# Eight units of table preparation moved out of the input projection, and one wait of VectorE left out, in a two-layer hybrid backbone step

## The edit

Three edits, in numbers per layer:

- In `project`, blocks 0 to 11 keep two pieces each, blocks 12 to 19 get one. That is 32 in place of 40.
- `attention` turns 2 pieces between the values' transposes and the scores (`IN_OPENING`). `rwkv` turns 2 ahead of its first matmul and 2 behind its value transposes (`IN_KEYS`, twice). That is 6 of the 8.
- The other 2 have no new place in the code. 112 pieces are gone at the start of `scoring`, so query blocks 14 and 15 get one each where they had none.
- VectorE no longer waits for `k_stored` ahead of L710. SyncE still waits for both stores at the end of its own list.

```
-IN_PROJECT, IN_SCORES, ... = 2, 2, 1, 1, 2, 2, 1, 1, 1
+IN_OPENING, IN_KEYS, IN_SCORES, ... = 2, 2, 2, 1, 1, 2, 2, 1, 1, 1
+BLOCKS_WITH_TWO = 12
...
+def in_project(n):
+    return 2 if n < BLOCKS_WITH_TWO else 1
...
 project, ScalarE:
                     nc.scalar.copy(pT[:, 2 * m, :], bank[b][:, 0:TOK]).then_inc(free[b], 1)
-                    rows_act(c, act, IN_PROJECT)
+                    rows_act(c, act, in_project(2 * m))
                     if m + 2 < N_PIN:
                         split_high(c, s, act, AT_IN, m + 2, ws, at("proj", 2 * m + 1))
-                    rows_act(c, act, IN_PROJECT)
+                    rows_act(c, act, in_project(2 * m + 1))
 project, TensorE:
-                    rows_pe(c, pe, IN_PROJECT)
+                    rows_pe(c, pe, in_project(n))
 attention, ScalarE (behind the copy of the turned values) and TensorE (ahead of the wait for that copy):
+                rows_act(c, act, IN_OPENING)
+                rows_pe(c, pe, IN_OPENING)
 attention, VectorE:
                 dve.wait_ge(tables_in, 16 * 8)
-                dve.wait_ge(S["k_stored"], 32)
                 nc.vector.tensor_copy(kctx[:, :], pT[:, KB, 0:P])
 rwkv, ScalarE (behind tanh and sigmoid; behind exps(0)):
+                rows_act(c, act, IN_KEYS)
...
+                rows_act(c, act, IN_KEYS)
 rwkv, TensorE (behind the wait for the tables; behind the value transposes):
+                rows_pe(c, pe, IN_KEYS)
...
+                rows_pe(c, pe, IN_KEYS)
```

More of the change, by code:

```diff
@@ L35 @@
 BUFS = 9
-IN_PROJECT, IN_SCORES, IN_VALUES, IN_GRAMS, IN_LEVEL, IN_CHUNKS, IN_SCAN, IN_OUT, IN_Q = 2, 2, 1, 1, 2, 2, 1, 1, 1
+IN_OPENING, IN_KEYS, IN_SCORES, IN_VALUES, IN_GRAMS, IN_LEVEL, IN_CHUNKS, IN_SCAN, IN_OUT, IN_Q = 2, 2, 2, 1, 1, 2, 2, 1, 1, 1
+BLOCKS_WITH_TWO = 12
 SLOTS = 4
```

## The program it belongs to

```
h = x * (1 + scale1) + shift1
p = h @ w_in                                  # project: 1024 -> 2560 features, 20 blocks of 128
att = attention over the own window and the context, rotated queries and keys, softmax
rw  = rwkv7 scan in both directions (chunks of 64 tokens)
cvo = short convolution
x = LayerNorm(ALPHA * x + gate1 * (concat(att, rw, cvo) @ w_out))
h = x * (1 + scale2) + shift2
q = h @ wq ; scores against 2 x 128 keys per head ; top 16 of each half ; top 16 of the sums
act = gelu(sum_d u_tab[e] * h) ;  out = sum over experts e of (g * act) * v_tab[e]
x = LayerNorm(ALPHA * x + gate2 * out)
```

## Where the time went without the edit

| Stage of layer 0 | from, us | to, us | pieces turned in it |
|---|---|---|---|
| begin (both norms, modulation) | 0 | 104.2 | 0 |
| project | 104.2 | 278.7 | 40 |
| attention | 278.7 | 381.7 | 18 |
| rwkv | 381.7 | about 640 | 48 |
| output | about 640 | about 742 | 8 |
| scoring | about 742 | 849.1 | 14 |
| experts and finish | 849.1 | about 1937 | 0 |

### Its profile

How to read it: one execution, slowest core, us unless ns; L and a number is a source line. 1 busy time by engine, 2 the same in 40 slices (tenths; PEclk the granted TensorE clock), 3 DMA queues, 4 the chain that set the end, 5 groups by cost and what they waited for, 6 DMA issues and landing times. The chain is left out here.

```text
span 3725.0 us, 36147 instructions
## 1 busy us (share of the span) xinstructions
PE 2730.9 (73%) x12342; PEld 1691.5 (45%) x12342; DVE 1901.9 (51%) x4344; ACT 939.6 (25%) x2400; POOL 889.3 (24%) x810
## 2 busy tenths in 40 slices
PE   4776688593777888888757767877757777777775
PEld 2675578591222333333227656867712222222222
DVE  1214644578854444445551236554887555555555
ACT  1334433341111111111123344333311111111111
POOL 0001000002443444344410100000044444444442
PEclk7897799796999999999979868988879999999998
DMA  8997599786999999999979876996689999999995
GB/s 347 372 415 270 210 362 328 277 297 268 420 420 420 417 419 419 418 410 420 420 283 408 344 276 224 355 344 261 230 336 419 419 420 418 414 420 415 420 416 247
DMA packets 249735, 1340.75 MB, mean 360 GB/s; under 512 B 31178, under 2 KB 33738, under 8 KB 139218
## 3 DMA queue, kind: packets, MB, share of 16 engines
q0 software_dynamic: 110592, 805.36, 52.3%
q10 hardware_dynamic: 112192, 409.09, 29.3%
q1 hardware_dynamic: 26772, 123.99, 8.6%
HBM read 1195.69 MB, written 276.86 MB: 395 GB/s over the span
## 5 line engine op out<-in xcount | busy, mean ns | idle before, releaser
L1865 PE MATMUL acc<-exp_uv,exp_diag 128*128 128x512 f32 x3072 | 1432.8, 612 | 559.0 <-ACT exp_diag L1834 558.7
L1734 DVE CUSTOM_DVE_ANT_0 exp_uv<-exp_uv,h_tok 128x1024 f32<-128x1024 f32 x768 | 940.8, 1226 | 906.6 <-DMA exp_uv<-uv_rows,exp_eid 904.5
L1701 POOL DMA_INDIRECT exp_uv<-uv_rows,exp_eid x768 | 850.6, 1107 | 2103.3 <-PE acc L1865 1099.6
L1865 PEld LDWEIGHTS acc<-exp_uv,exp_diag 128*128 128x128 f32 x3072 | 566.9, 193 | 1413.3 <-issue 1413.1
L1843 ACT ACTIVATE exp_gel<-exp_dot 128x2 f32<-128x2 f32 x384 | 78.0, 203 | 1623.8 <-DVE exp_dot L1734 1623.8
L313 ACT COPY rows<-rows_bank 128x512 f32<-128x512 f32 x512 | 276.6, 589 | 508.6 <-PE rows_bank L298 279.5
L298 PE MATMUL rows_bank<-ident,rows 128*128 128x128 f32 x2048 | 292.9, 290 | 104.5 <-ACT rows L313 104.5
L298 PEld LDWEIGHTS rows_bank<-ident,rows 128*128 128x128 f32 x2048 | 243.9, 149 | 145.5 <-issue 142.5
L1834 ACT ACTIVATE exp_diag<-ident,exp_w 128x128 f32<-128x128 f32 x768 | 259.9, 385 | 0.3 <-issue 0.2
L562 PE MATMUL project_bank<-project_hs,project_ws 128*128 128x384 f32 x960 | 189.2, 354 | 23.5 <-DVE project_hs L550 23.5
L562 PEld LDWEIGHTS project_bank<-project_hs,project_ws 128*128 128x128 f32 x960 | 177.6, 200 | 24.1 <-DVE project_hs L550 24.1
(11 more groups left out here) (295 smaller groups left out, 2508.4 us busy)
## 6 DMA issues: line engine op xcount, KB each, us to landing
rows<-in_u ACTq DMA_DIRECT2D x256, 512.0 KB, 8.6
uv_rows<-in_v ACTq DMA_DIRECT2D x256, 512.0 KB, 9.5
uv_rows<-rows ACTq DMA_DIRECT2D x256, 512.0 KB, 8.7
ring<-in_w_ada SPq DMA_DIRECT2D x48, 1024.0 KB, 8.9
ring<-in_w_in SPq DMA_DIRECT2D x20, 1024.0 KB, 8.8
ring<-in_wq SPq DMA_DIRECT2D x16, 1024.0 KB, 8.3
exp_uv<-uv_rows,exp_eid POOLq DMA_INDIRECT x768, 11.6
ring<-in_w_out SPq DMA_DIRECT2D x8, 1024.0 KB, 13.4
```

What stands on the lines that cost most here:

```text
L1701: nc.gpsimd.indirect_dma_start(buffer_of(n)[:, :], None, uv_rows, bass.IndirectOffsetOnAxis(eid[:, t, k:k + 1], 0)).then_inc(c.landed[land ...
L1734: V.tensor_tensor_reduce(buffer_of(n)[:, 0:D], buffer_of(n)[:, 0:D], h_tok[:, t, :], 1.0, 0.0, ALU.mult, ALU.add, dot[:, j % 8, n % G:n % ...
L1865: ins = nc.tensor.matmul(acc[2 * t + h][:, :], diag[:, n % DIAGS, :], buffer_of(n)[:, D + 512 * h:D + 512 * h + 512], start=(k == 0), stop ...
```

## On the chip

Change in run time: -1.7%.

The kernel before takes 3725.53 us (median of four runs, 3720.67 to 3726.07), the changed kernel 3661.51 us (3657.93 to 3663.34). The ratio is 0.9825, 95% interval 0.9813 to 0.9837: 64 us less, where I had forecast 52. The profiled execution of after took 3661.49 us (span 3659.7), 65.3 us less than that of before. In brackets, `issue` means that the profile shows nothing that the engine waited for, and `PEq` is TensorE's sequencer at the change of stages.

The account below looks back on a forecast made before the run. Project was taken to be bound by DMA, a block's cost set by its number of pieces. The terms summed to -52.4 us, from 3726.8 to 3674.4 us profiled; with the median 1.4 us lower, the forecast was 3673 us, range 3664 to 3684.

Parts of the forecast that it names:

- the clock's help: Rival: fewer TensorE gaps raise the clock, layer 1's attention falls to layer 0's duration, opening pieces get cheaper; 3664 us, chance 0.14.
- Project: Blocks 12 to 19: one piece each makes TensorE the slower, 5.12 us a block; saves 21.2 and 22.2 us.
- The expected 310 GB/s: Sign in the profile after: DMA in project's blocks 12 to 19 at some 310 GB/s instead of 417.
- the empty queue: Attention's opening: DMA no longer full at project's end, so moved pieces meet an empty queue; argued against a 3688 us rival.
- VectorE's wait: Attention's opening: without waiting for the stores VectorE starts at once and scores come 5.4 and 6.4 us sooner.
- The step on what is late next: Attention's opening, layer 0: TensorE is late next, through its two pieces at the lower clock, 3.88 us.
- rwkv's opening and scoring: Costs of the pieces placed there: 0.5 us per layer in rwkv's opening and 0.9 in scoring.
- The cover that I named: rwkv's opening: ScalarE's 5.97 us of idle time covers its copies; without cover the cost is bounded by 3.9 us.
- The pieces behind these places keep their numbers: Everything else: later pieces keep their numbers and DMA time, so other stages get no term in the sum.
- The slower side: Rival: each moved piece holds TensorE 4.0 us in openings and scoring, 64 us in all; 3735 us, chance 0.03.

Follow-up runs that it names:

- bunched kernel: Changed kernel with the same 32 pieces in project, two behind each of blocks 0 to 15 and none behind 16 to 19: 3671.81 us, ratio 0.9853.
- the runs with three and four pieces there: Changed kernel with three or four pieces at each of rwkv's two opening places, taken out of project (30 or 28 left): 3658.99 and 3655.64 us.
- 38 pieces ahead with empty openings: Changed kernel with 38 pieces in project and none in the openings of attention and rwkv: 3694.84 us, ratio 0.9908.
- 40 ahead with full openings: Changed kernel with 34 pieces in project and six in the openings: 3671.08 us, ratio 0.9849.
- The filler: Changed kernel with 16 transposes of the identity added on TensorE behind the two pieces of attention's opening, ahead of the scores: 3658.51 us, ratio 0.9824.
- the kernel with 29 pieces: Changed kernel with 29 pieces in project, three in attention's opening, four at rwkv's first place and two at its second: 3663.93 us, ratio 0.9827.

## Looking back

### Why the prediction was right, and where it was off

The measured 3661.5 us lies outside the forecast's own range, 3664 to 3684 us, and inside the wider one of 3657 to 3696, which was drawn to take in the clock's help. The terms of the sum held; what went beyond them came from a stage to which the prediction gave nothing, so that the wider range holds the result is partly luck.

*Project.* -21.2 and -22.2 forecast, -21.1 and -22.1 measured; blocks 5.06 us apart against 5.12. The bunched kernel and those with 28 to 38 pieces bear out the rule behind it, that a block's cost is the larger of matmuls and DMA. The expected 310 GB/s were 361, because I had not counted the queue that blocks 0 to 11 leave; so the moved pieces didn't meet the empty queue that the prediction expected there (DMA share 0.91 in attention's opening), and ScalarE still had no store to wait for in it.

*VectorE's wait.* -5.4 and -6.4 forecast, -6.2 and -6.2 measured. The step on what is late next was wrong in layer 0: I had said TensorE, through its two pieces at the lower level (3.88 us). They took 1.04 and 1.06 us at the upper one, and VectorE's chain ended last. The chain took 7.7 us (257.51 to 265.18) against the 7.5 that I kept. The kernel before with the wait alone left out has no pieces there and needs the same 8.47 us, which shows that they don't count.

*rwkv's opening and scoring.* +0.5 and +0.9 per layer forecast, 0.0 and +0.2 measured. The cover that I named held, and by the runs with three and four pieces there was almost none to spare. The terms are smaller than what two executions of untouched stages differ by, so the runs don't resolve them.

*What was missing: rwkv's body, -5.7 and -4.7.* "The pieces behind these places keep their numbers" was the step that failed, in the literal sense. The pieces behind the openings came two earlier, since two of the eight went to scoring. By the table above that shift goes with 4.6 us per layer (334.7 to 330.1), with the openings empty or holding six. This is a relation over eleven kernels of one profiled execution each. Two of them test it directly: 38 pieces ahead with empty openings are short like after, and 40 ahead with full openings are long like before. The three kernels with more pieces in rwkv's opening fall outside it. Of its cause only the last part is seen, shorter store waits and a higher clock behind them, which make up nearly all of the difference; why the stores land sooner stays open.

*The clock.* The rival had asked for layer 1's attention to fall to layer 0's and for cheaper pieces: 3664 us, nearest to the result. The opening's clock rose from 0.62 to 1.00. Attention in layer 1 lost 3.2 us, but in layer 0 it gained 1.7, and both are small against the spread of that stage between kernels, so no help of the clock in attention is shown. The bulk of the surplus lay elsewhere: the number was near for the wrong stage. The Trainium skill's rule, "TensorE: Matmul & The Clock Gate", section "Part 1: The HAM clock gate (the 'warmup' mystery)", is that activity of the array releases the throttled state. The filler's layer 0 agrees with it, 2.80 to 1.71 us for the same 16 matmuls.

*The slower side* asked for 4.0 us per moved piece. In the openings a piece cost nothing, so it had no ground; at scoring's end a piece costs 3.0 us by the kernel without pieces in the openings (18 for six).

### What to carry to other kernels

Price a moved transfer by the place it comes to: the same piece cost 2.8 us in a stage full of DMA, 3.0 us at the end of scoring, and nothing in an opening with two at each place. With one more the bill came behind the place: a wait of 4.96 us behind attention's scores, and about 3 us per layer in rwkv's body. Where a store's landing holds up an engine that needs none of its data, take out the wait. And when a shift changes which numbered buffer or address a later stage meets, compare the later stages too, with more than one execution.

### What the runs showed of the hardware that I had not expected

A wait of TensorE can be followed by a stretch at the lower clock level, so that it costs more than its own length, but the runs show this as a relation only. Ahead of a sweep's last products a wait of 2.04 to 2.82 us was followed by 8.2 to 8.7 us in all 11 cases, one of 1.95 us or less by 7.1 us, but for two sweeps of the kernel with 29 pieces (1.72 us, then 8.1, and 1.94 us, then 8.7). Behind 3.4 to 3.6 us of waiting the 16 first scores took 2.2 to 3.1 us in the kernels with pieces in the opening, behind 1.6 to 1.9 us 1.7. Of the latter only the filler's layer 0 had its opening at 1.00, as the former mostly had, and 2.80 us behind 1.36 (layer 1 of the kernel with 29 pieces, with 1.21 us more of waiting ahead of its third piece) is against it.

Executions of one kernel spread more on the other chips than on the first, where fewer were taken: the kernel before had 5.4 us over four runs there, and 14 to 17 us over seven to eleven runs on the three others. Gains of 2 to 3 us per layer, seen in a stage of one trace, can't be confirmed by such times.
